# Decode attention of a hybrid decoder step: window rows in 2 KB runs, half gathers first, masks added on the way out of PSUM, the maximum in pieces

**Profiler page.** How to read it: one execution, slowest core, us unless ns; L and a number is a source line. 1 busy time by engine, 2 the same in 40 slices (tenths; PEclk the granted TensorE clock), 3 DMA queues, 4 the chain that set the end, 5 groups by cost and what they waited for, 6 DMA issues and landing times.

```text
span 2200.7 us, 33694 instructions
## 1 busy us (share of the span) xinstructions
PE 2053.4 (93%) x13952; PEld 1846.2 (84%) x13952; DVE 904.2 (41%) x1719; ACT 768.3 (35%) x1557; POOL 559.5 (25%) x455
## 2 busy tenths in 40 slices
PE   6998899799989999686999999999999999999997
PEld 4765599788766677455999998999999999999997
DVE  4773311166576777374211133453124214313414
ACT  5132311255466777343322232333023113202313
POOL 0640000255244444222212221122122122112120
PEclk9989899799978999798999999999999999999999
DMA  9204134465132232767111113111111111111122
GB/s 361 89 1 123 41 73 104 126 238 197 71 77 78 63 87 63 258 258 282 48 48 49 47 50 108 39 43 45 49 49 39 49 49 39 49 49 40 47 58 79
DMA packets 217072, 201.54 MB, mean 92 GB/s; under 512 B 38198, under 2 KB 199966, under 8 KB 208264
## 3 DMA queue, kind: packets, MB, share of 16 engines
q1 hardware_dynamic: 205126, 131.40, 20.9%
q0 software_dynamic: 9216, 67.11, 7.9%
q10 hardware_dynamic: 2578, 0.88, 0.2%
HBM read 177.62 MB, written 21.58 MB: 91 GB/s over the span
## 4 chain that ended last, share of the span: by engine, by line
PE 51%; DMA 1%; DVE 0%; ACT 0%; SPq 0%; issue 0%; ACTq 0%; DVEq 0%
PE ps L2230 17%; PE ps L2228 17%; PE ps L2229 17%; PE ps L2374 1%; DMA tail<-in_w_in 1%; DMA tail<-x_keep 1%; PE ps L2395 0%; DVE tail L2739 0%; ACT tail L2568 0%; DVE tail L2715 0%; SPq L2340 0%; SPq L2353 0%; ACT tail L2559 0%; DVE tail L2657 0%; ACT tail L2473 0%
## 5 line engine op out<-in xcount | busy, mean ns | idle before, releaser
L2228 PE MATMUL ps<-tail,tail 128*128 128x356 f32 (+2 forms) x2304 | 757.5, 329 | 12.3 <-POOL tail L2626 9.5
L2230 PE MATMUL ps<-tail,tail 128*128 128x356 f32 (+2 forms) x2304 | 751.1, 326 | 0.0
L2229 PE MATMUL ps<-tail,tail 128*128 128x356 f32 (+2 forms) x2304 | 749.2, 325 | 0.0
L2626 POOL TENSOR_TENSOR tail<-tail,tail 128x1024 fp32r<-128x1024 f32 x96 | 232.2, 2419 | 927.7 <-ACT tail L2473 927.7
L2228 PEld LDWEIGHTS ps<-tail,tail 128*128 128x128 f32 x2304 | 436.1, 189 | 15.3 <-POOL tail L2626 9.7
L2229 PEld LDWEIGHTS ps<-tail,tail 128*128 128x128 f32 x2304 | 436.2, 189 | 2.6 <-issue 0.2
L2230 PEld LDWEIGHTS ps<-tail,tail 128*128 128x128 f32 x2304 | 436.3, 189 | 0.0
L2473 ACT ACTIVATE tail<-tail 128x1024 fp32r<-128x1024 f32 x96 | 101.0, 1053 | 323.1 <-PE ps L2230 314.6
L2657 DVE SCALAR_TENSOR_TENSOR tail<-ps,mod,tail 128x346 f32<-128x346 f32 (+2 forms) x120 | 68.7, 572 | 347.7 <-PE ps L2230 337.7
L1683 POOL TENSOR_SCALAR pr<-pr,row_reciprocals,gT 128x640 f32<-128x640 f32 (+7 forms) x128 | 98.8, 781 | 145.0 <-DVE row_reciprocals L1809 142.4
L2528 ACT ACTIVATE tail<-tail,tail 128x346 f32<-128x346 f32 (+2 forms) x96 | 56.0, 583 | 195.5 <-DVE tail L2697 100.2
(11 more groups left out here) (492 smaller groups left out, 2987.8 us busy)
## 6 DMA issues: line engine op xcount, KB each, us to landing
tail<-in_w_ff SPq DMA_DIRECT2D x64, 512.0 KB, 3.9
wada_late<-in_w_ada SPq DMA_DIRECT2D x32, 512.0 KB, 4.1
wada<-in_w_ada SPq DMA_DIRECT2D x4, 2048.0 KB, 11.7
tail<-in_w_in SPq DMA_DIRECT2D x16, 512.0 KB, 3.7
x_keep<-xT SPq DMA_DIRECT2D x1, 4224.0 KB, 24.1
h_keep<-hT SPq DMA_DIRECT2D x1, 4224.0 KB, 13.4
tail<-x_keep SPq DMA_DIRECT2D x1, 4224.0 KB, 13.7
xrow<-in_x_prompt SPq DMA_DIRECT2D x8, 512.0 KB, 8.2
```

The source lines that it names most:

```text
L2228: pe.matmul(out, whi[:, kw, :], xlo(kx), start=(i == 0), stop=False)
L2229: pe.matmul(out, wlo[:, kw, :], xhi(kx), start=False, stop=False)
L2230: mm = pe.matmul(out, whi[:, kw, :], xhi(kx), start=False, stop=(i == n - 1))
L2626: pool.tensor_tensor(wlo[:, x % 2], wraw[:, x % 2], whi[:, x % 2], ALU.subtract).then_inc(w_split, 1)
```

**Old kernel.**

| what | value |
| --- | --- |
| time, median of 3 runs | 2201.22 us (2199.24 to 2216.53) |
| the profiled execution's own time | 2202.53 us |
| its span | 2200.7 us |
| mean granted clock of TensorE, share of full speed | 0.954 |
| TensorE busy | 2053.4 us (93%) |
| VectorE / ScalarE / GpSimd busy | 904.2 / 768.3 / 559.5 us |
| first and last decode work on TensorE | 890.5 us / about 1021 us |
| first transfer of the tail issued | 1022.7 us |

**Task.**

```python
PAST_LEN = 4096; SLC_BLOCK = 64; N_SELECT = 16; WINDOW = 512; DEC_BATCH = 8; DEC_SEQ = 4
N_Q_HEADS = 8; N_KV_HEADS = 2; HEAD_DIM = 64
...
def masked_softmax(s, mask):
    s = jnp.where(mask, s, NEG_INF)
    p = jnp.where(mask, jnp.exp(s - jnp.max(s, axis=-1, keepdims=True)), 0.0)
    return p / jnp.maximum(jnp.sum(p, axis=-1, keepdims=True), TINY)

def attend_shared(q, k, v, dist, mask, table):
    s = jnp.einsum('ngrtd,nsgd->ngrts', q, k).astype(jnp.float32) + shared_bias(table, dist)
    p = masked_softmax(s, mask)
    return jnp.einsum('ngrts,nsgd->ngrtd', p.astype(v.dtype), v), p
...
def win_sample(q, k_new, v_new, buf_k, buf_v, q_pos, past_len, table):
    w_buf = buf_k.shape[1]
    keys = jnp.concatenate([buf_k, k_new.astype(buf_k.dtype)], axis=1)
    vals = jnp.concatenate([buf_v, v_new.astype(buf_v.dtype)], axis=1)
    kpos = past_len - w_buf + jnp.arange(keys.shape[1])
    dist = q_pos[:, None] - kpos[None, :]
    mask = (dist >= 0) & (dist <= WINDOW)
    o, _ = attend_shared(q, keys, vals, dist, mask, table)
    return o, keys[:, -w_buf:], vals[:, -w_buf:]
...
def slc_sample(q, k_new, v_new, idx, ok, q_pos, cache_k, cache_v, layer, page_table, table):
    n, g, r, t, hd = q.shape
    kk = idx.shape[-1]
    past_blk = page_table.shape[1] * PAGE_SIZE // SLC_BLOCK
    pb = PAGE_SIZE // SLC_BLOCK
    n_ar = jnp.arange(n)[:, None, None, None]
    g5 = jnp.arange(g)[None, :, None, None, None]
    s_ar = jnp.arange(SLC_BLOCK)
    jc = jnp.minimum(idx, past_blk - 1)
    phys = page_table[n_ar, jc // pb]
    rows = (jc % pb)[..., None] * SLC_BLOCK + s_ar
    kg = cache_k[layer, phys[..., None], rows, g5].reshape(n, g, t, kk * SLC_BLOCK, hd)
    vg = cache_v[layer, phys[..., None], rows, g5].reshape(n, g, t, kk * SLC_BLOCK, hd)
    kpos_past = (idx[..., None] * SLC_BLOCK + s_ar).reshape(n, g, t, -1)
    kok_past = jnp.broadcast_to((ok & (idx < past_blk))[..., None], idx.shape + (SLC_BLOCK,)).reshape(n, g, t, -1)
    new_blk = q_pos // SLC_BLOCK
    chosen = jnp.any((idx[..., None] == new_blk) & ok[..., None], axis=3)
    k_nb = jnp.broadcast_to(k_new.transpose(0, 2, 1, 3)[:, :, None], (n, g, t, t, hd)).astype(kg.dtype)
    v_nb = jnp.broadcast_to(v_new.transpose(0, 2, 1, 3)[:, :, None], (n, g, t, t, hd)).astype(vg.dtype)
    kg = jnp.concatenate([kg, k_nb], axis=3)
    vg = jnp.concatenate([vg, v_nb], axis=3)
    kpos = jnp.concatenate([kpos_past, jnp.broadcast_to(q_pos, (n, g, t, t))], axis=3)
    kok = jnp.concatenate([kok_past, chosen], axis=3)
    return slc_attend(q, kg, vg, kpos, kok, q_pos, table)
```

**Change tried.** Window rows are laid so that one partition holds four successive keys, which makes each run 2 KB instead of 512 bytes; the window biases follow that order. The window loads of batch 1's keys wait until five groups of batch 0 are transposed. The gathers wait for the first window; the first half of batch 0's keys is gathered in eight gathers of half a buffer (`fine_rows`), and groups 1 and 2 need only the first of the two. The block mask is added where the scores of groups 2 to 8 leave PSUM, and in place for group 1. The maximum over the past is taken in four pieces and joined, the exponential runs in four pieces with sums that are joined, and the scaling in two. TensorE starts to transpose batch 1's weights before batch 0's outputs are kept (as far as the banks allow), and no longer waits for the second selection.

```diff
 
 
 
+FINE = 4
+
+
 def table_steps(nc, e, sb, sem):
 
 
...
         dve.tensor_scalar(pf[:, :], pf[:, :], 8.0, e.consts[:, C_SUB:C_SUB + 1], ALU.mult, ALU.add).then_inc(row_index_step, 1)
         dve.wait_ge(row_index_step, 2)
         dve.tensor_copy(e.rowidx[:, :], pf[:, :]).then_inc(row_index_step, 1)
+        early = pf[:, 0:2 * FINE].rearrange("p (m h) -> p m h", h=2)[:, :, 0]
+        for s in range(2):
+            dve.tensor_scalar(pfine[:, s, :], early, 2.0, float(s), ALU.mult, ALU.add).then_inc(row_index_step, 1)
+        dve.wait_ge(row_index_step, 5)
+        dve.tensor_copy(e.rowfine[:, :], pfine[:, :, :].rearrange("p s m -> p (s m)")).then_inc(row_index_step, 1)
 
     return loads, store_line, spread, loaded, clear, queries, lines, compressor_bias, near_bias, mask_row, keep_line, keep_compressor_bias, rows
 
...
         selection_step, maxima_done, exps_done, weights_scaled = ([sem(f"{n}{b}") for b in range(NBAT)] for n in (
             "selection_step", "maxima_done", "exps_done", "weights_scaled"))
         rows_kept, rows_turned = sem("rows_kept"), sem("rows_turned")
+        first_halves = [sem(f"first_half_landed{i}") for i in range(M)]
+        partial_maxima = sem("partial_maxima")
+        mx = sb("mx", [P, NBAT, 4])
+        parts_sum = sb("parts_sum", [P, NBAT, 4])
         orow = sb("orow", [P, P])
         c_chain = sem("chain")
         block = c.enter_context(nc.Block())
         bank = e.bank
         rows = [x.rearrange("a b (c s) g d -> (a b c) (s g d)", s=CHK) for x in (e.cache_k_slc, e.cache_v_slc)]
+        fine_rows = e.cache_k_slc.rearrange("a b (c s) g d -> (a b c) (s g d)", s=CHK // 2)
         NG = -(-NTL // 4)
         NGA = NG // 2
         BY_ACT = (0, 2, 3)
...
         @block.sync
         def _(sp):
             def window(n, slots, landed, cache):
-                sp.dma_start(slots[n % M], cache[0, n].rearrange("(j p) g d -> p j (g d)", p=P)).then_inc(landed[n % M], 16)
+                sp.dma_start(slots[n % M], cache[0, n].rearrange("(p j) g d -> p j (g d)", j=4)).then_inc(landed[n % M], 16)
 
             for n in range(M):
                 window(n, kwin, window_keys_landed, e.cache_k_win)
+            sp.wait_ge(keys_turned, 5 * M)
             for n in range(M, 2 * M):
-                sp.wait_ge(keys_turned, n - M + 1)
                 window(n, kwin, window_keys_landed, e.cache_k_win)
             for n in range(M):
                 window(n, vwin, window_values_landed, e.cache_v_win)
...
 
         @block.gpsimd
         def _(pool):
-            for x in range(NBAT * 16):
+            load_wait(pool, window_keys_landed[0], 1)
+            for s in range(2):
+                for m in range(M):
+                    pool.indirect_dma_start(ring[m][:, s * CHK // 2:(s + 1) * CHK // 2, :].rearrange("p s x -> p (s x)"), None, fine_rows,
+                                            bass.IndirectOffsetOnAxis(ap=e.rowfine[:, s * M + m:s * M + m + 1], axis=0))\
+                        .then_inc((first_halves, ring_landed)[s][m], 16)
+            for x in range(M, NBAT * 16):
                 kv, b, half, m = x // 16, x // 8 % 2, x // 4 % 2, x % 4
                 if 8 <= x < 24:
                     pool.wait_ge(keys_turned, KG * ((x - 8) // 8) + M * (4 * half + 4) + m + 1)
...
                     z = KG * b + M * y + m
                     if y == 0:
                         load_wait(pe, window_keys_landed[m], b + 1)
-                    elif (y - 1) % 4 == 0:
+                    elif b == 0 and y == 1:
+                        load_wait(pe, first_halves[m], 1)
+                    elif (y - 1) % 4 == 0 or (b == 0 and y == 3):
                         x = 8 * b + (y - 1) // 4 * 4 + m
                         load_wait(pe, ring_landed[x % NR], x // NR + 1)
                     if z >= M:
...
                         a = (t - TWIN) * P
                         src = Sw[b][:, a:min(a + P, WIN + NS)]
                     else:
-                        pe.wait_ge(weights_scaled[b], 3)
+                        pe.wait_ge(weights_scaled[b], 3 if t < TSLC + CHK else 4)
                         a = (t - TSLC) * P
                         src = Ss[b][:, a:min(a + P, W)]
                     mm = pe.transpose(bank[y % 4][0:src.shape[1], (t % 4) * P:(t % 4 + 1) * P], src, e.ident)
...
                         pe.matmul(bank[6][:, 256:256 + NBK], e.sumr, sc[:, 0:NBK], start=True, stop=True).then_inc(selection_step[b], 1)
 
             for b in range(NBAT):
+                for y in range(NG):
+                    turn(b, y)
                 if b:
                     pe.wait_ge(outputs_kept, b)
-                pe.wait_ge(selection_step[1], 2)
-                for y in range(NG):
-                    turn(b, y)
                 pe.wait_ge(turned_kept_act, NGA * (b + 1))
                 pe.wait_ge(turned_kept_dve, NGA * (b + 1))
 
...
                 act.wait_ge(maxima_done[b], i + 1)
                 act.activation(s, s, ACT.Exp, bias=st[:, b, i:i + 1], accum_out=st[:, b, 3 + i:4 + i]).then_inc(exps_done[b], 1)
 
+            def part(b, i):
+                act.wait_ge(maxima_done[b], 3)
+                s = Ss[b][:, i * QW:(i + 1) * QW]
+                act.activation(s, s, ACT.Exp, bias=st[:, b, 2:3], accum_out=parts_sum[:, b, i:i + 1]).then_inc(exps_done[b], 1)
+
             def keep_turned(b):
                 for y in range(0, NG, 2):
                     act.wait_ge(weights_turned, NG * b + y + 1)
...
                         softmax(b, 0, Sc[b][:, :])
                     if y == 2:
                         softmax(b, 1, Sw[b][:, :])
-                    if b and y == 5:
-                        softmax(0, 2, Ss[0][:, :])
+                    if b and y in (0, 1):
+                        part(0, 2 * y)
+                        part(0, 2 * y + 1)
             act.wait_ge(scores_done, 2 * GRP)
             keep_turned(0)
-            softmax(1, 2, Ss[1][:, :])
+            for i in range(4):
+                part(1, i)
             act.wait_ge(values_done, 1)
             keep_turned(1)
 
...
                     dve.wait_ge(scores_done, g - 1)
                 dve.tensor_copy(kt[:, 4 * (g % 2) + 1, :], bank[1][:, :]).then_inc(keys_kept_dve, 1)
 
+            by_block = lambda t: t.rearrange("p (s j c) -> p s j c", s=4, c=4)
+
+            def block_mask(b, y):
+                half = (y - 1) // 4
+                return scs[b][:, half * 32:half * 32 + 32].unsqueeze(1).unsqueeze(3).to_broadcast([P, 4, 32, 4])
+
             def evac(b, y):
                 g = GRP * b + y
                 dve.wait_ge(scores_done, g + 1)
-                dst = Sw[b][:, 0:WIN] if y == 0 else Ss[b][:, (y - 1) * 512:y * 512]
-                dve.tensor_copy(dst, bank[(5, 7)[g % 2]][:, :]).then_inc(scores_kept, 1)
+                src = bank[(5, 7)[g % 2]][:, :]
+                if y == 0:
+                    dve.tensor_copy(Sw[b][:, 0:WIN], src).then_inc(scores_kept, 1)
+                elif y == 1:
+                    dve.tensor_copy(Ss[b][:, 0:512], src).then_inc(scores_kept, 1)
+                else:
+                    tt(by_block(Ss[b][:, (y - 1) * 512:y * 512]), by_block(src), block_mask(b, y), ALU.add).then_inc(scores_kept, 1)
+
+            def mask_first(b):
+                dve.wait_ge(scores_kept, GRP * b + 2)
+                v = by_block(Ss[b][:, 0:512])
+                link(tt(v, v, block_mask(b, 1), ALU.add))
+
+            def tail_bias(b):
+                dve.wait_ge(scores_kept, GRP * (b + 1))
+                last = Ss[b][:, PAST // 2:PAST].rearrange("p (s c) -> p s c", c=P)[:, :, P - 8:P]
+                link(tt(last, last, e.btail[:, :].rearrange("p (c s) -> p s c", s=CHK), ALU.add))
 
             def block_sums(b):
                 weights(b, 0, Sc[b][:, :])
...
 
             def window_bias(b):
                 dve.wait_ge(scores_kept, GRP * b + 1)
-                link(tt(Sw[b][:, 0:TS], Sw[b][:, 0:TS], e.winhead, ALU.add))
-                link(tt(Sw[b][:, WIN - P:WIN], Sw[b][:, WIN - P:WIN], e.btail[:, :], ALU.add))
+                by_run = Sw[b][:, 0:WIN].rearrange("p (j k) -> p j k", j=4)
+                link(tt(by_run[:, :, 0], by_run[:, :, 0], e.winhead, ALU.add))
+                last = by_run[:, :, 3 * P // 4:P]
+                link(tt(last, last, e.btail[:, :].rearrange("p (k j) -> p j k", j=4), ALU.add))
                 top(b, 1, Sw[b][:, :])
 
             def select(b):
...
                     link(dve.max(m8[:, :], x[:, :]))
                     link(dve.match_replace(x[:, :], m8[:, :], x[:, :], -1.0))
                 link(dve.tensor_scalar(x[:, :], x[:, :], 0.0, NEG, ALU.is_ge, ALU.mult))
-                dve.sem_inc(selection_step[b], 1)
-
-            def tail_bias(b):
-                dve.wait_ge(scores_kept, GRP * (b + 1))
-                last = Ss[b][:, PAST // 2:PAST].rearrange("p (s c) -> p s c", c=P)[:, :, P - 8:P]
-                link(tt(last, last, e.btail[:, :].rearrange("p (c s) -> p s c", s=CHK), ALU.add))
-
```

(47 more changed lines are left out.)

**After the run.** Faster: a run takes 0.57% less time than it did.

| | before | after |
| --- | --- | --- |
| median | 2203.62 us (20 runs, 2198.24 to 2222.49) | 2189.91 us (20 runs, 2184.83 to 2207.75) |
| profiled execution, span | 2200.7 us | 2189.2 us |
| stage: first decode product of TensorE to first transfer of the tail | 132.2 us | 117.0 us |
| first batch: to the first product of batch 1 | 50.3 us | 39.9 us |
| second batch: to the first transposed weight | 39.4 us | 32.1 us |

The ratio is 0.9943, with a 95% interval of 0.9924 to 0.9962: by it 12.5 us less (8.4 to 16.7), while the medians differ by 13.7. Six of the 20 runs before (2216 us and more) and five of those after (2203 us and more) form a slower group, and both the medians and the ratio include them. The profiled executions differ by 11.5 us, of which the stage gives 15.1; the stage after began 5.1 us later (895.60 against 890.51 us) and what follows it was 1.5 us shorter.

A forecast was written before the change was run, and what follows sets the result against it. The decode stage runs alone, so time saved in its chain of waits comes off the end in full. Savings of 12 + 5 + 3 = 20 us gave 2181 us, with a range of 2174 to 2190.

The forecast's parts named there:

- the likeliest outcome: Whole kernel: time within 1% of before, chance 0.59, against 0.37 for over 1% faster and 0.04 for slower.
- Twelve us in the first batch: Decode start: windows land near 895 us, four key groups run meanwhile, batch 0's scores end near 929 instead of 940.85.
- the bytes are the same: First batch's transfers: second half of batch 0 still lands near 916 to 919 us, later if window transfers take their share.
- Five us in the second batch: Batch 1: waits of 4.98 and 3.40 us go; about 2.2 us of maxima and 2 us of new waits remain.
- Three us in the end: Stage end, DMA engines full at 387 GB/s: shorter vector chain mostly hidden, cheaper value windows and earlier products give 3 us.
- The strongest way to a slower result: Decode stage: late half gathers lose the 12 us, some 7 us of new waits against 5; about 2204 us.

The follow-up runs named there:

- the start of the change alone: Kernel before with only window rows in 2 KB runs, gathers after the first window and first gathers halved; ratio 0.9974 (0.9946 to 1.0002).
- the start put back: Kernel after with window rows in 512-byte runs, whole gathers issued at once, batch 1's windows released one by one; ratio 1.0003 (0.9972 to 1.0033).

**Why the prediction was wrong, and what of it held.**

The prediction was 2181 us, 20 us less, as a sum of 12 us in the first batch, 5 in the second and 3 in the end of the decode stage. Measured were 2189.91 us and a ratio of 0.9943 (0.9924 to 0.9962), 12.5 us less. The direction and the likeliest outcome (within 1%) came true, and the median lies at the very edge of the range of 2174 to 2190. But the sum was too large: its third term had the wrong sign, and its first was too large.

The main cause of the gain is that TensorE no longer stands still: in the first batch, where it waited for windows in 512-byte rows until 24.1 us into the stage (now 5.5), and in the second, where vector work in single long instructions held up its key copies. The first batch went from 50.3 to 39.9 us in the profiled run, the second from 39.4 to 32.1. The main cause of the missing part is the end, which the gathers of the past values set and which became longer, 45.1 instead of 42.4 us.

Point by point:

- *Twelve us in the first batch, because the windows land early and four key groups run while the rest arrives.* Right in mechanism, too large. In the profiled kernel after it was 10.4 us; with the start of the change alone in the kernel before, the first batch took 43.0 us (7.4 less), and in two more kernels with the same start 42.5 and 43.8, so 10.4 was the best of the four. The part that failed is "the bytes are the same", by which the second half of the keys was to land 25.5 to 28.5 us into the stage (916 to 919 us, less the 890.5 at which the stage began): its last gather was read 28.9 to 30.3 us in. The forecast had said that the window transfers of batch 1 might take a share, and priced none: by then the DMA engines had moved 10.3 to 10.8 MB, where batch 0's keys and windows are 9.4, and at some 414 GB/s an estimate is 2 to 3 us. (Its 361 GB/s for the gathers before counts the windows as well.) What also was not in the sum is TensorE's clock. Where it waited 1.73 us in all for the gathers of key group 5, the first of the second half of the past, the rest of the batch took 11.01 us at full clock; where it waited 2.7 to 4.0 us, 12.63 to 13.54 us at a granted clock of 0.86 to 0.80. With dummy transposes ahead of these gathers and of the first ones it was 11.01 us again.
- *Five us in the second batch, from the waits of 4.98 and 3.40 us.* Right about the waits: those of TensorE on vector and scalar copies fell from 9.2 us (4.98, 3.40, 0.81) to 4.4 (2.81, 0.20, 0.39, 1.04), 4.8 us less. The forecast's own terms, 8.38 us less 2.2 and 2 of waits that remain or are new, give 4.2 and not 5. The batch gained 7.3 us, in the kernel after and also with the start put back (32.1 us in both); the other 2.6 us are TensorE's own work, 27.7 us instead of 30.3, at a granted clock of 1.00 instead of 0.91. They were not forecast, and without them the total would have missed by more, so that part is luck. Nor do they follow from the shorter wait alone: behind a wait of 2.8 us the same twelve transposes took 1.50 us in three kernels and 2.79 us in three others, as long as behind the 4.98 us of before. What decides between the two stays open; in the three slow ones the stretch behind the last key gather of the first batch had run at 0.78 to 0.86, in the three fast ones at 1.00.
- *Three us in the end, where the DMA engines are full, from cheaper value windows and earlier products.* This step failed: the end took 2.7 us more. That the shorter vector chain would be hidden was right: putting batch 1's masks, maximum and scaling back as they were made that chain 3.1 us longer and the end not longer but 0.7 us shorter (44.4 us). That the transfers would gain was wrong: the last value gather was read 36.7 us after the first transposed weight, before 36.2, and cheaper windows changed nothing in that (36.4 us with them in the kernel before, 36.8 without them in the kernel after). With half of each value gather left out the end fell to 38.6 us, so the gathers do set it. The 16 buffers of values pass through a ring of 8 that TensorE empties, and the first gather of batch 1's values was issued 11.3 us after the first transposed weight in both kernels. And the earlier weights did harm: TensorE got to the last products early, waited 0.63, 2.09 and 1.82 us for their rows, and ran them at a granted clock of 0.67, 8.4 us from the last gather to the tail instead of 6.2.
- *The strongest way to a slower result*, half gathers that complete only with the whole queue while exponentials and maxima hold up the key copies, did not come about: the rows were read from 7.2 us into the stage on, while the later gathers were still under way, and the waits for copies fell.

The Trainium skill, in "TensorE: Matmul & The Clock Gate", section "HAM oscillation — how this bites in real kernels", describes products that start at the lower clock each time after a wait for DMA. The traces agree for the last products, though not each time: the work of TensorE behind the last value gather took 6.51 us at a granted clock of 0.67 after such waits, which is a mix of its two levels, 1.2 and 2.4 GHz, and 4.42 us at full clock where dummy transposes filled them; but behind waits of only 0.56 and 2.06 us it took 4.46 us, at full clock too.

Taken apart, the start alone gave 6.6 us of the stage (ratio 0.9974, 0.9946 to 1.0002) and the vector pieces alone 4.3 us (ratio 1.0003, 0.9972 to 1.0033); the times alone don't resolve either. Together that is 10.9 us, where the whole change gave 15.1 in its profiled run. In the second batch and in the end the two parts add up to within half a microsecond; what is over is in the first batch, where that run was the best of those with this start. With a first batch of about 43 us, an estimate from these runs is 43 + 32 + 45 = 120 us, 12 less than the 132.2 of before and close to the measured 12.5; whether the runs without a trace had such a first batch is not shown.

It stays open in part why the last value gather came 1.4 us later in two of the kernels (38.1 and 38.2 us after the first transposed weight). In the one with the dummy transposes the first gather of batch 1's values was issued 2.2 us later, after TensorE had stood still for 2.03 us; in the one with batch 1's vector work put back it was issued as in the kernel after.

**What to carry to other kernels.**

Before pricing a shorter chain, ask what the next thing is that the engine will wait for: here weights that were ready 3 us sooner met value rows that came no sooner. Waits of TensorE for DMA of about 2 us can cost as much again behind them, through the granted clock; so a stage whose engine arrives just ahead of its data may be slower than one in which it arrives just after (45.1 us against 44.4). An end that the gathers set was shortened by fewer bytes (38.6 us) and not by faster work beside them; an earlier release of the ring's buffers might do it too, which no run tested.

**What the runs showed of the hardware that was not expected.**

- With the same start, the same work of TensorE behind the last key gather took 11.01, 12.63 (twice) and 13.54 us, after waits of 1.73, 2.74, 2.87 and 4.01 us, at a granted clock of 1.00, 0.86, 0.86 and 0.80: one microsecond more of waiting was followed by 1.6 us more of work. The length of a wait alone does not decide it: behind single waits of 2.81 or 2.82 us the same twelve transposes took 1.50 us in three kernels, at 1.00, and 2.79 us in three others, at 0.50 or 0.51.
- The first half gathers (512 KB each) were issued 1.24 us apart, but read about 2 us apart (902.84, 904.88, 906.83, 908.74 us), while the DMA engines moved 313 GB/s; from 911 us on they moved 414 to 423 GB/s. The Trainium skill, in "DMA: Bandwidth & Descriptors", section "Measured (HBM→SBUF, 128 partitions, SWDGE, issued from GpSimd)", has 425 GB/s for 16 MB in one transfer; the trace comes close to it in that later stretch. The shorter rows of the half gathers are not the reason for the 313: where the gathers were not held for the first window, the engines moved 411 GB/s from 900 to 904 us, before the first gather of whole rows was issued (904.32 us). What the reason is stays open.
- An add of the block mask while the scores leave PSUM cost no more than the copy that it replaced: 0.68 to 0.69 us each for 512 elements.
